# Layer tails of a two-layer conv/pool encoder: conv outputs into the low-part array, both prompt turns earlier, third gate inside the taps

### What does this kernel compute?

```python
h = rms_norm(x, norm_g);  u = h @ w_in                       # 512 conv values, 512 gates, 512 pooling inputs
a = u[:512] * sigmoid(u[512:1024])                           # the gate
y = depthwise_conv31(history + a) + conv_b
c = silu(layer_norm(y))                                      # over the 512 conv channels
z = pooled_means(u[1024:]) @ pool_w * pool_scale
x = x + concat(c, z) @ w_out
h = rms_norm(x, norm_ffn)
x = x + (dense SwiGLU in layer 0 | top-2-of-8 SwiGLU experts in layer 1)
```

### Which lines change?

Five edits. The conv outputs of all three blocks go to y_cols, which lies over the first half of a_lo (where the low parts of the silu outputs are written later, over the same columns), and SP and ACT lose the two waits that guarded raw slot 0. PE turns both prompt blocks before w_out(0, 1), turns both back after it, and does w_out(2, 0) in one piece; in layer 0 pe_hT(1, 0) goes behind w_out(1, 1). DVE does the layer norm of both blocks and the first early low part before add(0). ACT squares block 0 after the silu of block 1. DVE does the third gate between taps 24 and 25 of channel block 1 instead of after tap 30. POOL issues the router's seven small loads (layer 1) before it waits for c_lo and makes the low part of the last w_out tile.

```diff
--- before.py
+++ after.py
@@ -156,7 +156,7 @@
         stage_p = [place("stage_p0", CH, offset=s0 + 3584), place("stage_p1", CH, offset=s0)]
         stage_c = place("stage_c", 4 * CH, offset=at["raw"] + 2 * TILE * 4)
 
-        y_prompt = place("y_prompt", NCB * SEQ, offset=at["raw"])
+        y_cols = place("y_cols", NCB * TOK, offset=at["a_lo"])
         prm_rows = place("prm_rows", 3 * P, offset=at["w_lo"] + 5 * TILE * 4)
 
         diag = [place("diag2", 32 * P, offset=at["w_hi"] + 2 * TILE * 4),
@@ -246,17 +246,12 @@
 
         def y_sb(i, c):
 
-            if i == 0:
-                return cext(c)[:, CHIST + SEQ:CHIST + SEQ + P]
-            o = c * SEQ + (i - 1) * P
-            return y_prompt[:, o:o + P]
+            o = c * TOK + TB_ORDER[i] * P
+            return y_cols[:, o:o + P]
 
         def y_all(i):
 
-            if i == 0:
-                four = ext[:, 0:NCB * CEXT].rearrange("p (c t) -> p c t", t=CEXT)
-                return four[:, :, CHIST + SEQ:CHIST + SEQ + P]
-            return y_prompt[:, :].rearrange("p (c t) -> p c t", t=SEQ)[:, :, (i - 1) * P:i * P]
+            return ht_view(y_cols, TB_ORDER[i], 0)
 
         def ln_psum(i):
             return ps[:, LN_BANK[i], :].rearrange("p (c t) -> p c t", t=P)
@@ -601,7 +596,6 @@
                 else:
                     for kind in ("g0", "g1"):
                         sp_expert_tile(sp, MAIN[0], 0, kind)
-                sp.wait_ge(S["c_lo"], NTB * (l + 1))
                 if l == 0:
                     sp_dense(sp, dense)
 
@@ -840,9 +834,9 @@
                 make_hi(act, WOUT_SLOT[3], GEN_WOUT[l][3])
 
                 def prompt_y(c):
-                    return act.activation(y_prompt[:, c * SEQ:(c + 1) * SEQ], prompt_psum(c), ACT.Identity, bias=bias(c))
+                    return act.activation(y_cols[:, c * TOK:c * TOK + SEQ], prompt_psum(c), ACT.Identity,
+                                          bias=bias(c))
                 act.wait_ge(S["conv_a_done"], l + 1)
-                act.wait_ge(lo_ready[WOUT_SLOT[0]], GEN_WOUT[l][0] + 1)
                 prompt_y(0)
                 prompt_y(1)
                 act.wait_ge(S["pe_conv_done"], 2 * l + 2)
@@ -864,10 +858,10 @@
                 act.wait_ge(S["conv_step"], CONV_STEPS * (l + 1))
                 prompt_y(2)
                 prompt_y(3).then_inc(S["y_ready"], 1)
-                act_square(act, n + 1, 0)
                 normalize(1)
                 normalize(2)
                 gain_silu(1)
+                act_square(act, n + 1, 0)
                 gain_silu(2)
                 if l == 0:
                     act_hT(act, n + 1, 0)
@@ -1221,10 +1215,11 @@
                 gated(l, 1)
                 dve.wait_ge(S["gated"], 4 * l + 2)
                 conv(l, (0, True, 10, TAPS), (0, False, 10, TAPS))
-                conv(l, (1, True, 0, TAPS), (1, False, 0, TAPS))
+                conv(l, (1, True, 0, 25), (1, False, 0, 25))
+                gated(l, 2)
+                conv(l, (1, True, 25, TAPS), (1, False, 25, TAPS))
                 dve.wait_ge(S["conv_step"], steps[0])
                 dve.sem_inc(S["conv_a_done"], 1)
-                gated(l, 2)
                 dve.wait_ge(S["gated"], 4 * l + 3)
                 dve.wait_ge(S["st_copied"], NST * l + 2)
                 conv(l, (2, False, 0, 4))
@@ -1260,15 +1255,15 @@
                     else:
                         expert_lo(MAIN[0], i)
                 n = 2 * l + 1
-                add(0)
                 moments(l, 1)
                 moments(l, 2)
                 shift(l, 1)
+                shift(l, 2)
+                early_lo(0)
+                add(0)
+                c_low(l, 1)
                 mean_square(n, 0)
-                shift(l, 2)
                 norm_row(n, 0)
-                c_low(l, 1)
-                early_lo(0)
                 c_low(l, 2)
                 if l:
                     dve.wait_ge(S["rw_loaded"], 16)
@@ -1873,18 +1868,17 @@
                     pe.wait_ge(S["z_lo"], 4 * l + g + 1)
                 w_out(0, 0)
                 w_out(1, 0)
+                turn_y(1)
+                turn_y(2)
                 pe.wait_ge(S["c_lo"], NTB * l + 1)
                 w_out(0, 1).then_inc(S["y_blk"], 1)
-                turn_y(1)
-                turn_y(2)
-                w_out(2, 0, (0,))
                 turn_back(1)
-                w_out(2, 0, (1,)).then_inc(S["wout_used"], 1)
                 turn_back(2)
+                w_out(2, 0).then_inc(S["wout_used"], 1)
                 if l == 0:
-                    pe_hT(2 * l + 1, 0)
                     pe.wait_ge(S["c_lo"], NTB * l + 2)
                     w_out(1, 1).then_inc(S["y_blk"], 1)
+                    pe_hT(2 * l + 1, 0)
                 else:
                     pe_xT(0)
                     pe.wait_ge(S["c_lo"], NTB * l + 2)
@@ -2030,8 +2024,6 @@
                 make_lo(pool, WOUT_SLOT[2], GEN_WOUT[l][2])
                 pool.wait_ge(S["z_done"], 4 * (l + 1))
                 load_gain(2 * l + 1)
-                pool.wait_ge(S["c_lo"], NTB * l + 1)
-                make_lo(pool, WOUT_SLOT[3], GEN_WOUT[l][3])
                 if l == LAYERS - 1:
                     pool.dma_start(iota, a["c_iota"]).then_inc(S["iota_loaded"], 16)
                     pool.dma_start(rw_raw[:, :].rearrange("p (k e) -> p k e", k=KD),
@@ -2041,6 +2033,8 @@
                     pool.dma_start(e384[:, :], a["c_xrow"]).then_inc(S["e_loaded"], 16)
                     pool.dma_start(e128[:, :], a["c_yrow"]).then_inc(S["e_loaded"], 16)
                     pool.dma_start(rb[:, :], a["router_b"].to_broadcast([P, NE])).then_inc(S["rb_loaded"], 16)
+                pool.wait_ge(S["c_lo"], NTB * l + 1)
+                make_lo(pool, WOUT_SLOT[3], GEN_WOUT[l][3])
                 ln_scale(l, 1)
                 ln_scale(l, 2)
                 scales(2 * l + 1)
```

### Where does the old version spend its time?

How to read it: one execution, slowest core, us unless ns; L and a number is a source line. 1 busy time by engine, 2 the same in 40 slices (tenths; PEclk the granted TensorE clock), 3 DMA queues, 4 the chain that set the end, 5 groups by cost and what they waited for, 6 DMA issues and landing times.

```text
span 1323.0 us, 15794 instructions
## 1 busy us (share of the span) xinstructions
PE 1288.6 (97%) x6218; PEld 1088.0 (82%) x6219; DVE 989.5 (75%) x1048; ACT 805.1 (61%) x822; POOL 188.8 (14%) x179
## 2 busy tenths in 40 slices
PE   7999999999999999899999999999999999999996
PEld 7987888888888988787788888888888888888885
DVE  5995533333334995679988888889889888888895
ACT  5673422323224574468777777777777777777772
POOL 3771200000001783120000000000000000000130
PEclk9999999999999999799999999999999999999998
DMA  9332995344241222699999999999999999999991
GB/s 305 114 104 88 400 410 200 127 127 127 95 159 55 72 88 68 229 376 388 395 396 388 392 396 385 390 377 382 386 383 381 390 372 393 383 370 378 394 386 52
DMA packets 180705, 373.73 MB, mean 282 GB/s; under 512 B 7173, under 2 KB 60869, under 8 KB 180631
## 3 DMA queue, kind: packets, MB, share of 16 engines
q1 hardware_dynamic: 169062, 336.31, 70.0%
q0 software_dynamic: 9344, 34.26, 6.7%
q10 hardware_dynamic: 2224, 2.18, 0.5%
HBM read 345.89 MB, written 26.82 MB: 282 GB/s over the span
## 4 chain that ended last, share of the span: by engine, by line
PE 85%; DVE 9%; DMA 2%; ACT 2%; issue 1%; POOL 0%; SPq 0%; DVEq 0%; ACTq 0%
PE ps L359 26%; PE ps L361 26%; PE ps L360 26%; DVE ps L1045 5%; PE ps L1809 2%; DVE w_lo L336 2%; PE ps L1610 1%; DMA raw<-in_moe_w_gate 1%; ACT w_hi L689 1%; DMA hist<-in_state_pool 1%; PE ps L1561 1%; DMA ext<-in_norm_mix 0%; PE ps L1642 0%; DMA raw<-in_moe_w_up 0%; PE ps L1518 0%
## 5 line engine op out<-in xcount | busy, mean ns | idle before, releaser
L336 DVE TENSOR_TENSOR w_lo<-raw,w_hi 128x2048 fp32r<-128x2048 f32 x300 | 685.3, 2290 | 124.1 <-ACT w_hi L689 80.4
L689 ACT ACTIVATE w_hi<-raw 128x2048 fp32r<-128x2048 f32 x264 | 506.0, 1918 | 151.3 <-PE ps L361 129.5
L359 PE MATMUL ps<-w_hi,xT_hi 128*128 128x512 f32 x704 | 279.8, 397 | 0.5 <-DVE xT_lo L1126 0.5
L361 PE MATMUL ps<-w_hi,xT_lo 128*128 128x512 f32 x704 | 274.9, 390 | 0.0
L360 PE MATMUL ps<-w_lo,xT_hi 128*128 128x512 f32 x704 | 274.2, 389 | 0.0
L361 PEld LDWEIGHTS ps<-w_hi,xT_lo 128*128 128x128 f32 x704 | 132.1, 188 | 28.7
L359 PEld LDWEIGHTS ps<-w_hi,xT_hi 128*128 128x128 f32 x704 | 132.2, 188 | 26.4 <-DVE xT_lo L1126 0.7
L360 PEld LDWEIGHTS ps<-w_lo,xT_hi 128*128 128x128 f32 x704 | 132.4, 188 | 26.1
L359 PE MATMUL ps<-w_hi,a_hi 128*128 128x512 f32 x360 | 142.8, 397 | 0.0
L360 PE MATMUL ps<-w_lo,a_hi 128*128 128x512 f32 x360 | 141.3, 393 | 0.0
L361 PE MATMUL ps<-w_hi,a_lo 128*128 128x512 f32 x360 | 141.3, 392 | 0.0
(11 more groups left out here) (216 smaller groups left out, 1535.1 us busy)
## 6 DMA issues: line engine op xcount, KB each, us to landing
raw<-in_moe_w_down SPq DMA_DIRECT2D x88, 1024.0 KB, 8.0
raw<-in_moe_w_gate SPq DMA_DIRECT2D x80, 1024.0 KB, 8.0
raw<-in_moe_w_up SPq DMA_DIRECT2D x80, 1024.0 KB, 7.8
x_rows<-ext POOLq DMA_DIRECT2D x6, 2048.0 KB, 25.6
raw<-in_w_in SPq DMA_DIRECT2D x11, 1024.0 KB, 7.6
raw<-in_dense_w_gate SPq DMA_DIRECT2D x11, 1024.0 KB, 6.1
raw<-in_dense_w_up SPq DMA_DIRECT2D x11, 1024.0 KB, 8.0
raw<-in_dense_w_down SPq DMA_DIRECT2D x11, 1024.0 KB, 5.0
```

Source lines behind the costliest of these rows:

```text
L336: dve.tensor_tensor(slot(w_lo, s), slot(raw, s), slot(w_hi, s).bitcast(F32), ALU.subtract)\
L359: pe.matmul(out, lh, rh, start=start, stop=False)
L361: return pe.matmul(out, ll, rh, start=False, stop=stop)
L689: act.activation(slot(w_hi, s), slot(raw, s), ACT.Copy).then_inc(hi_ready[s], 1)
```

### What were the times without the change?

| what | value |
|---|---|
| runs | 1320.16, 1320.57, 1325.82 us (median 1320.57) |
| the profiled execution | 1324.92 us |
| its span, first to last instruction | 1323.0 us |
| PE busy in the span | 1288.6 us, 97% |
| DVE, ACT, POOL busy | 75%, 61%, 14% |
| mean granted TensorE clock | 0.992 |
| w_out and routing of layer 0, of layer 1 | about 95 to 132 us, 496 to 557 us |

### Did it help?

Faster: a run takes 0.68% less time than it did.

The changed kernel takes 1312.26 us (median of four runs, 1311.45 to 1313.27) against 1320.37 of the kernel before beside it: a ratio of 0.9932, 95% interval 0.9916 to 0.9948. The profiled execution went from 1324.92 to 1312.55, its span from 1323.0 to 1310.4. The forecast was 1313.3.

What follows compares the result with a forecast made beforehand. PE, busy 97% of the span, was taken to bound the kernel. Layer 0's 0.7 and layer 1's 10.9 made 11.6 us, so 1324.92 - 11.6 = 1313.3 us, range 1308 to 1318.

Steps and rivals of the forecast that it cites:

- Loads and clock, layer 1: Layer 1's end: early up-tile loads remove PE's 3.5 us stall at pe_xT(1) and 6.0 us from half-speed clock.
- Third gate: Each layer's taps: the earlier gate starts the sample convolution 1.47 us earlier, but only DVE's 0.65 wait is gained.
- Both turns: Each layer: prompt turns ahead of w_out(0, 1) let matmuls cover the layer norm, removing the 0.72 us turn-back wait.
- new wait 0.7 in layer 0: Layer 0's FFN transposes: PE waits 0.7 us because DVE's split now comes ahead of the second block's add.
- ACT's last conv outputs and the 2 us of cover before the turn: Before the prompt turns: ACT finishes near 103.0, PE arrives near 105.3; each microsecond beyond that cover costs PE one.
- GpSimd: Layer 1: seven DMA issues first delay w_out's last conversion to near 506.9; PE wants it near 510, so no cost.
- the third rival: Layer 1: stretched GpSimd issues make w_out's last conversion late, stalling PE and lowering the clock: 1327 us, chance 0.05.
- I carry every microsecond through to the end of the kernel.: After the routing and layer 0, PE runs without real gaps, so gains at layer ends reach the kernel's end in full.
- The median: Runs before differ by 5.3 to 5.7 us through the slow-clock stretch; the changed kernel lands at 1313.3 either way.
- The first rival: All runs of before have the slow-clock stretch, so the changed kernel takes 1309.0 us; chance 0.18.
- the second: Layer 1: a new wait at pe_xT(1) keeps 2 us of stall and half the stretch: 1318.3 us, chance 0.15.

Runs made afterwards that it cites:

- third version: Changed kernel with layer 0's first normalised-row transposes back ahead of w_out(1, 1) and the sample's first layer norm one tap pair earlier: 1310.64 us.
- the loads alone: Kernel before with only the conv outputs moved to the low-part array and SP's and ACT's waits for raw slot 0 gone: 1315.02 us, ratio 0.9948.
- the filled version: Kernel before with 14 useless matmuls of 512 columns added in layer 1 ahead of pe_xT(1), where PE stood: 1318.76 us.
- the c_lo wait back: Changed kernel with SP again waiting for c_lo ahead of the expert loads, in both layers: 1314.69 us.
- the second and third execution of before: Unaltered kernel before, profiled again; the three further executions took 1324.05, 1326.66 and 1325.80 us.
- the orders back: Changed kernel with the new orders on PE, DVE and ACT undone, early loads and moved third gate kept: 1314.13 us.
- GpSimd back: Changed kernel with layer 1's seven small loads again behind the low part of the last w_out tile: 1312.22 us.

### Why was the prediction right, and where its sizes were off?

The mechanism held at each step: the up tiles go out behind the gate tiles, the add waits for PE, no stall at pe_xT(1), full clock to the experts, the turn-back's wait gone, a short new wait at the transposes of layer 0. The sum was 11.6; the profiled execution became 12.4 shorter. What was off are sizes, and two assumptions: that the terms add, and that all of the gain reaches the end.

- *Loads and clock, layer 1* (3.5 + 6.0 = 9.5): 9.69, of which 3.95 are the standing and 5.74 the clock. This is their price with everything else as before. The prediction added it to the gate and the orders as if they were independent, and ending the late load is only one of two ways to end the 3.5 us: with gate and orders changed and the loads late, 0.66 us of the stop is left and the clock stays up. The sum came out all the same because it counted the stop once, under the loads; measured in that order, the loads first and gate and orders beside early loads, the parts are 9.69 + 1.76 + 1.52 = 12.97, near the 12.88.
- *Third gate* (0.65 a layer): 0.88. The prediction took the bracket on DVE's first layer-norm row as the whole gain. It was right not to take PE's 1.47 us: 0.91 of them came back at the sample's turn-back, where PE waits for the layer norm (before, then changed):

```profile
93.71 0.66 PE L1824 MATMUL ps<-ident,ext 128*128 128x128 f32 x4 [0.84 <-ACT ext L820]
```

```profile
92.75 0.66 PE L1819 MATMUL ps<-ident,y_cols 128*128 128x128 f32 x4 [1.75 <-ACT y_cols L814]
```

  DVE's first layer-norm row now starts at 89.04, 0.80 earlier once the 0.16 between the first markers is taken off, and in the changed kernel it starts 0.09 before the taps' row ends:

```profile
74.94 14.19 DVE L1039 SCALAR_TENSOR_TENSOR ps<-ext,prm,ps 128x256 f32<-128x256 f32 x36
89.04 0.69 DVE L1048 BATCH_NORM_STATS2 bn<-ps 128x6 f32<-128x512 f32 x1
```

- *Both turns* (0.72 a layer, new wait 0.7 in layer 0): two altered orders gave 2.03, of which 2 x 0.79 are the sample's turn-back (92.05 against 92.75, and 0.09 more because this execution's first marker is that much later), so the wait at L1486 cost about 0.45. With it the orders' 1.52 make (1.52 + 0.45) / 2 = 0.99 a layer. The same mistake: the bracket was taken for the price. What the 0.27 above the bracket consist of, no run separates. The new wait itself was 0.63:

```profile
130.38 1.09 PE L1486 MATMUL ps<-ident,ext 128*128 128x128 f32 x8 [0.63 <-DVE ext L998]
```

- *ACT's last conv outputs and the 2 us of cover before the turn.* ACT has the wait of the earlier trace rows still (1.61) and ends near 102.7, PE turns at 105.16 without a wait. The cover held, 2.4 us.
- *GpSimd.* The conversion starts at 499.87 and ends at 504.48, where 506.9 was forecast (layer 1 as a whole comes 1.5 us earlier by then); PE doesn't wait for it, and the third rival had no ground.

```profile
499.32 0.54 POOL L2035 DMA_DIRECT2D rb<-in_router_b  x1
499.87 4.61 POOL L331 TENSOR_TENSOR w_lo<-raw,w_hi 128x2048 fp32r<-128x2048 f32 x1
```

- *"I carry every microsecond through to the end of the kernel."* This held but for half a microsecond. Of 12.88 the span kept 12.6, with 0.16 from the kernel's start: 0.44 were given back behind the first expert matmul, about half of it in one wait for the last down tile:

```profile
1279.29 1.92 ACT L683 ACTIVATE w_hi<-raw 128x2048 fp32r<-128x2048 f32 x1 [2.26 <-DMA raw<-in_moe_w_down]
...
1286.67 0.47 PE L354 MATMUL ps<-w_hi,mft_hi 128*128 128x512 f32 x1 [0.23 <-DVE mft_lo L1107]
```

That the gain itself brings this wait about isn't shown, as the experiments with the orders and GpSimd say. In the third version 0.6 of 2.03 us are missing from the median of the times.

*The median.* The first rival (all runs of before contain the stretch) is refuted by the time of the loads alone and by the granted clocks; the second and third by the trace. The prediction took the step between the runs, 5.3 to 5.7 in three of them, for the stretch; over 44 runs the groups are 4.1 apart, less than the 5.74 of the traces, and the filled version, free of the stretch in its profile, took 1318.76 where the lower group has 1320.09. So the lower group isn't quite at full clock either. Its mean granted clock is 0.995 in 20 of the 25 runs on record, where the changed kernel has 0.996 to 0.998: 0.002 of 1318 us are some 5 us at half speed, by an estimate from rounded figures, and worth 2 to 3 us. That is enough for the 1.3. Where this shorter stretch lies, no trace shows, and why all four profiled executions lie in the upper group, to which 16 of 44 timed runs belong, stays open.

### What carries over to other kernels?

A wait's bracket isn't what removing it brings. Here four waits brought 0.2 to 0.6 us more than their bracket, one brought less, and the largest of the small ones, 1.47 us, brought 0.88 because most of it came back at a later wait; so look first for the wait that stands behind it. If the clock falls behind a stop, the stop costs more than itself, and filling it with useless matmuls shows in one run how much. Two edits that each end the same stop don't add: put each back alone. Behind a gain, compare the end of the kernel over several executions before calling a new wait there its consequence.

### What did the runs show of the hardware?

Standing often has a price beside its length: 3.50 in the bracket cost 3.95 and then 5.74 of half speed; 0.72 cost 0.99; 0.66 cost 1.25; DVE's 0.65 cost 0.88. But 0.63 cost 0.45, as a difference of small numbers.

The clock's answer isn't told by a stop's length alone. After 0.66 us (the c_lo wait back) and after the 1.75 us ahead of the sample's turn-back in the changed kernel it stayed at 1.00. At the kernel's start, where PE stood 1.50 us for the pool state's load in the execution with the c_lo wait back, it fell:

```profile
22.00:24.00 2.00, 1.75 (x10) 1.76 (x11) 1.56 (x1) 0.93 (x4) 0.00 (x0) 0.61 1.11 350
24.00:26.00 2.00, 2.00 (x9) 2.00 (x8) 0.00 (x0) 1.88 (x6) 0.00 (x0) 0.54 1.09 347
```

In the changed kernel's profiled execution that wait was 0.18 and the clock 1.00, and the first marker came 2.14 earlier. This is a difference of executions and not of kernels (the second and third execution of before had it too), and it is as large as the small edits measured here.

The same is seen at one place in the experts, where PE waits 1.6 to 2.0 us for DVE in every profiled execution. In the version with the orders back the clock fell behind it (as in the one with GpSimd back), in the one with two orders altered it didn't, although its wait was no shorter (in each pair PE's waits on this line from 430 to 660 us, total, times, longest, then the window around the place; the clock is the mean of 25 us):

```profile
PE ps L354 <- DVE mft_lo L1107: 2.1, 2, 1.9
620.00:645.00 25.00, 23.08 (x98) 18.49 (x97) 21.71 (x13) 17.68 (x13) 0.00 (x0) 0.93 1.05 391
```

```profile
PE ps L354 <- DVE mft_lo L1107: 2.1, 2, 2.0
620.00:645.00 25.00, 23.04 (x105) 18.65 (x104) 22.60 (x15) 18.84 (x14) 0.00 (x0) 1.00 1.05 391
```

What decides it in such stops isn't shown. Behind the 3.4 to 3.7 us ahead of pe_xT(1) the clock fell in four of four profiled executions.
